# First expert layer of a hybrid decoder block: the cross-part addition moves from VectorE to GpSimd, and the gate tables begin two rounds later

## The chip, the cores and the metric

The kernel runs on one core of a Trainium2 chip. The metric is the device time of one execution in microseconds (us). A profiled execution has a time of its own beside its span, from the first to the last instruction; rows of the trace are from that one execution. The engines are TensorE (PE), VectorE (DVE), ScalarE (ACT), GpSimd (Pool, POOL) and SyncE (SP), each with its own queue of instructions.

## The reference

All is float32, for 256 tokens of width 2048. A GLA mixer and an NSA attention mixer are merged by gates and added to x; then comes the PEER expert layer, which the change touches. Cut to it:

```python
qp = (xt @ w_q).reshape(T, 8, 128)
s1, s2 = scores of each half of qp against 128 sub-keys
v1, i1 = top_k(s1, 16);  v2, i2 = top_k(s2, 16)
vals, flat = top_k(all 256 sums v1 + v2, 16)
experts = e1 * 128 + e2;  gates = softmax(vals)        # 8 heads x 16 picks a token
hid = gelu(einsum('cd,chkd->chk', xc, u_tab[experts]))
out = einsum('chk,chkd->cd', gates * hid, v_tab[experts])
x = x + out;  result = rmsnorm(x, final_g)
```

There are 16384 experts, each with a row of 2048 in u_tab and in v_tab.

## The kernel before, in words

The kernel doesn't gather the picked rows for most tokens. It multiplies all tokens with all experts and weighs the result with a gate table that is zero where an expert was not picked. The first 32 tokens (G) are done by gathering instead; the other 224 (NU) are in the dense path.

**Weight units.** All weights come as 400 units of 128 x 2048 float32 (1 MB). SyncE loads unit n into the raw slot n % 2 (w_raw, RAW = 2, line 284) as soon as both readers of the unit before it in the slot are done. ScalarE copies it to w_hi (hi, line 453), rounded to the form that TensorE takes, and VectorE subtracts to get the rest, w_lo (lo, line 1201: w_lo = w_raw - w_hi, two inputs in SBUF). w_hi and w_lo have four slots (SPLIT), so both engines prepare unit k + 3 (AHEAD) in step k, once TensorE has finished unit k. So a raw slot goes round by load, ScalarE copy, VectorE subtraction.

**First expert layer (function hidden on each engine).** It has 128 units of u_tab in 16 rounds (i = 0 to 15) of 8 units (k = 0 to 7). For each unit TensorE runs 16 chunks of two matmuls into PSUM bank k % 4 (lines 1097 and 1098). The first multiplies w_hi with both parts of the activations h2T, so that the bank holds a main part (columns 0 to 223) and a cross part (224 to 447); the second multiplies w_lo with the main part of the activations and adds to the cross part. The two parts have to be added. Two units make a pair m, and after every odd k:
- ScalarE copies the cross parts of both banks to hs (line 720, 448 elements a partition, semaphore hid_cross);
- VectorE, behind its lo of this step, adds the main parts from PSUM to it (line 1616, hid_summed);
- GpSimd multiplies with the row of RMS factors rs_row (hidden_scale, line 398, hid_scaled);
- ScalarE, one pair later, applies GELU into hst (hidden_out, line 702); after every second pair 448 KB are stored to hid_scratch (line 706). hs has two buffers and hst two halves.

TensorE starts pair m when the addition of pair m - 2 is done, since that frees its two banks (hid_summed, line 1094).

```python
act.activation(hs[:, j % 2, :].rearrange(...), psum[:, 2*(j%2):2*(j%2)+2, NU:2*NU], ACT.Copy)     # 720
dve.tensor_tensor(both, both, psum[:, 2 * q:2 * q + 2, 0:NU], ALU.add)                            # 1616
pool.tensor_tensor(both, both, rs_row[:, None, G:S].to_broadcast([P, 2, NU]), ALU.mult)           # 398
```

**Work woven into the rounds.** In rounds 0 to 7 VectorE also routes: two of the 16 routes a round (8 heads, two token tiles), each cut into parts 0 to 3, one ahead of the lo of each k (route, lines 1486 to 1520). Part 0 begins with the copy s_now (line 1496); part 1 is MAX8, FIND_INDEX8 and MATCH_REPLACE8 on the other key half; part 2 begins with a cast and the addition cand, then the same searches on 256 elements; part 3 is one-hot products, a reduction and small operations. ScalarE gives the exponential (route_exp).

The 14 gate tables, one for 16 tokens each, are built by VectorE (picks_hot: hot1a, line 1533, one instruction with two inputs in SBUF; hot2a, line 1537, 16 instructions), TensorE (table: 16 matmuls, line 1123), ScalarE (table_out: gate_a, line 685) and a store of 1 MB. The constants I_T1, I_T2, I_T3 = 4, 8, 13 say when: rounds 4 to 7 build one table each, beside the routes, and rounds 8 to 12 two each. Round I_T1 first turns the picks of token tile 0 (turn_picks), round I_T2 those of tile 1. In round 13 VectorE computes the indices for the gathers (gather_rows), which wants all tables done. GpSimd, after its scaling of round 13, issues v_load(0): the first load of h_in (line 391) and g_tab (line 393) for the second layer. VectorE needs it in round 15 at k = 4 (weights, line 1589).

**Second expert layer (experts_out).** It has another 128 units, of v_tab, three matmuls of 512 columns on each of 4 x 2 banks a unit (lines 1147 to 1149). Its first products use banks 4 to 7; banks 0 to 3 wait until the last pair of the first layer is out of them. The gathered rows of the first 32 tokens (ring, line 405) are worked off beside it.

The order on each engine's queue is written out by hand. The printed functions follow.

Of the kernel before, what the change touches and what calls it, by code (L numbers as in the profile page):

```python
# [11 lines left out]
ALU = mybir.AluOpType  # L12
ACT = mybir.ActivationFunctionType
# [3 lines left out]
P = 128  # L17
D = 2048
S = 256
# [16 lines left out]
PEER_H, PEER_NK, PEER_DK, TOPK = 8, 128, 128, 16  # L36
# [24 lines left out]
ROUTES = NT * PEER_H  # L61
# [3 lines left out]
NU = S - G  # L65
# [4 lines left out]
U_IT = PEER_NK // 8  # L70


I_T1, I_T2, I_T3 = 4, 8, 13
VB = 4


def hybrid_block(nc, io):

    ctx = ExitStack()
    with ctx:  # L80
# [9 lines left out]
        KB = 1024  # L90
# [13 lines left out]
        AT_W, AT_EVAC, AT_MIX, AT_YN, AT_NSA, AT_X, END = (n * KB - 192 for n in (1, 81, 89, 130, 162, 192, 208))  # L104
# [37 lines left out]
        region(AT_MIX, AT_MIX + 16 * KB, ("sc", [P, ROUTES, 2 * PEER_NK]))  # L142
        region(AT_NSA, AT_NSA + 8 * KB, ("qpT", [P, PEER_H, S]))

        region(AT_MIX + 16 * KB, AT_MIX + 32 * KB, ("hst", [P, 2, 4 * NU]), ("hs", [P, 2, 2 * NU]), ("rs_row", [P, S]), ("rt", [P, 3, ROUTES, TOPK]))
        region(AT_NSA + 16 * KB, AT_X, ("rtT", [P, 3, S]), ("rt16", [P, 3, TB]),
               ("iota", [P, PEER_NK]), ("s_now", [P, 2, PEER_NK]), ("s_cut", [P, 2, PEER_NK]), ("v_top", [P, 2, TOPK]),
               ("i_top", [P, 2, TOPK], U32), ("if_top", [P, 2, TOPK]), ("cand", [P, TOPK, TOPK]), ("cand_cut", [P, TOPK, TOPK]),
# [37 lines left out]
        psum = ctx.enter_context(nc.psum_tensor("psum", [P, 8, NB], F32))  # L186
# [44 lines left out]
        hid_st = sems("hid_stored0", "hid_stored1")  # L231
# [12 lines left out]
        def wait_alone(eng, s, value):  # L244

            eng.wait_ge(s, value)
            eng.nop(nofuse=True)
# [45 lines left out]
        def _(pool):  # L293
# [99 lines left out]
                pool.dma_start(g_tab[:, :, :, :], tab[:, :, ds(i * 2 * VB, 2 * VB), :].rearrange("b p c t -> p b c t")).then_inc(v_in, 16)  # L393

            def hidden_scale(m, q):
                wait_alone(pool, hid_summed, m + 1)
                both = hs[:, q, :].rearrange("p (a t) -> p a t", a=2)
                pool.tensor_tensor(both, both, rs_row[:, None, G:S].to_broadcast([P, 2, NU]), ALU.mult).then_inc(hid_scaled, 1)  # L398

            def gather(n):  # L400
# [41 lines left out]
        def _(act):  # L442
# [252 lines left out]
            def hidden_out(i, j):  # L695

                m, half = i * 4 + j, j // 2
                act.wait_ge(hid_scaled, m + 1)
                if j % 2 == 0 and not (isinstance(i, int) and i == 0):
                    act.wait_ge(hid_st[half], i * 16)  # L700
                o = (j % 2) * 2 * NU
                act.activation(hst[:, half, o:o + 2 * NU], hs[:, j % 2, :], ACT.Gelu_apprx_tanh).then_inc(hid_gelu, 1)
                if j % 2 == 1:
                    act.wait_ge(hid_gelu, m + 1)
                    dst = hid[2 * i + half] if isinstance(i, int) else hid[ds(i * 2 + half, 1), :, :].rearrange("a p n -> p (a n)")
                    act.dma_start(dst, hst[:, half, :]).then_inc(hid_st[half], 16)

            def hidden(i, routes=False, tile=None, one=False, two=False):
                for k in range(8):
                    if k % 4 == 3 and routes:  # L710
                        route_exp(i * 2 + k // 4)
                    hi(i * 8 + (U0 + k + AHEAD), k + AHEAD)
                    if k == 0 and tile is not None:
                        picks_out(tile)
                    if k % 2 == 1:
                        m, j = i * 4 + k // 2, k // 2
                        act.wait_ge(unit_done, i * 8 + (U0 + k + 1))
                        if not (isinstance(i, int) and m < 2):
                            act.wait_ge(hid_gelu, m - 1)
                        act.activation(hs[:, j % 2, :].rearrange("p (a t) -> p a t", a=2), psum[:, 2 * (j % 2):2 * (j % 2) + 2, NU:2 * NU], ACT.Copy).then_inc(hid_cross, 1)  # L720
                        if j:
                            hidden_out(i, j - 1)
                        elif not (isinstance(i, int) and i == 0):
                            hidden_out(i - 1, 3)
                    if k == 6 and one:
                        table_out(i - I_T1)
                    if k % 4 == 3 and two:
                        table_out(i * 2 + (k // 4 - I_T2 - I_T1))
                    if k == 4 and isinstance(i, int) and i == U_IT - 1:
                        weights_upper(0, 0)  # L730
# [44 lines left out]
        def _(pe):  # L775
# [310 lines left out]
            def hidden(i, tile=None, one=False, two=False):  # L1086
                for k in range(8):
                    n = i * 8 + (U0 + k)
                    m = i * 4 + k // 2
                    pe.wait_ge(hi_done, n + 1)  # L1090
                    pe.wait_ge(lo_done, n + 1)
                    if k % 2 == 0 and not (isinstance(i, int) and m < 2):
                        pe.wait_ge(hid_summed, m - 1)
                    s = k % SPLIT
                    for c in range(KC):
                        uh, ul = w_hi[:, s, c * P:(c + 1) * P], w_lo[:, s, c * P:(c + 1) * P]
                        pe.matmul(psum[:, k % 4, 0:2 * NU].rearrange("p (a t) -> p a t", a=2), uh, h2T[:, c, :, G:S], start=c == 0, stop=False, skip_group_check=True)  # L1097
                        ins = pe.matmul(psum[:, k % 4, NU:2 * NU], ul, h2T[:, c, 0, G:S], start=False, stop=c == KC - 1, skip_group_check=True)  # L1098
                    ins.then_inc(unit_done, 1)
                    if k == 0 and tile is not None:  # L1100
                        turn_picks(tile)
                    if k == 5 and one:
                        table(i - I_T1)
                    if k % 4 == 2 and two:
                        table(i * 2 + (k // 4 - I_T2 - I_T1))
# [46 lines left out]
            def experts(i, ks=range(8)):  # L1152
                for k in ks:
                    n = i * 8 + (V0 + k)
                    pe.wait_ge(hi_done, n + 1)
                    pe.wait_ge(lo_done, n + 1)
                    if k % VB == 0:
                        pe.wait_ge(wlow_done, i * 2 + (k // VB + 1))
                    first = isinstance(i, int) and i == 0 and k == 0
                    if first:  # L1160
                        pe.wait_ge(tab_out, NTAB)
                        pe.wait_ge(zero_done, 2)
                    products(k, 1, first)
                    if first:
                        pe.wait_ge(hid_summed, PEER_NK // 2)
                    products(k, 0, first).then_inc(unit_done, 1)

            experts(0)
# [20 lines left out]
        def _(dve):  # L1189
# [404 lines left out]
            def hidden(i, routes=False, one=False, two=False):  # L1594
                for k in range(8):
# [11 lines left out]
                            dve.wait_ge(rt_out, 2)  # L1607
                        picks_hot(tb)
                    lo(i * 8 + (U0 + k + AHEAD), k + AHEAD)
                    if k % 2 == 1:  # L1610

                        m = i * 4 + k // 2
                        q = k // 2 % 2
                        dve.wait_ge(hid_cross, m + 1)
                        both = hs[:, q, :].rearrange("p (a t) -> p a t", a=2)
                        dve.tensor_tensor(both, both, psum[:, 2 * q:2 * q + 2, 0:NU], ALU.add).then_inc(hid_summed, 1)  # L1616
                    if k == 0 and isinstance(i, int) and i == I_T3:
                        gather_rows()
                    if k == 4 and isinstance(i, int) and i == U_IT - 1:
# [129 lines left out]
```

## Time and profile before

| | us |
|---|---|
| median of 3 runs (lowest, highest) | 2471.36 (2461.99, 2473.02) |
| profiled execution, its own time | 2479.34 |
| its span | 2477.7 |
| TensorE busy | 2363.7 (95%) |
| VectorE busy | 1627.0 (66%) |
| ScalarE busy | 1145.8 (46%) |
| GpSimd busy | 355.8 (14%) |
| first expert layer, from about 970 to 1706 in the span | some 736 |

Busy times are sums of one engine's instructions. They overlap, and a high share over the span doesn't say which engine is the bound in a given stage; for that the stages have to be looked at one by one. In this text a round runs from ScalarE's last copy of hs (line 720) in the round before to its last one in this round.

### The profile page before, as it was taken

To read this page: it belongs to the slowest core of one execution; us is meant where nothing else is said; L and a number is where in the kernel's file an instruction comes from. 1 tells how busy PE (TensorE), PEld (TensorE's weight loads), DVE (VectorE), ACT (ScalarE), POOL (GpSimd) and SP (SyncE) were. 2 spreads that over 40 slices of the span, in tenths; PEclk is the share of its full clock that TensorE was granted. 3 is DMA by queue.
4 is the path that set the end of the run, shared out by engine and by line. 5 is a ranking of instruction groups with operands and counts; after the bars stand their busy time and mean duration, and the time that the engine had idled before them with its cause. 6 is when DMAs were issued, how large, how long until landed. Compare 5 with 4: busy or idle time off the path is not lost.

```text
span 2477.7 us, 33973 instructions
## 1 busy us (share of the span) xinstructions
PE 2363.7 (95%) x12326; PEld 2046.0 (83%) x12326; DVE 1627.0 (66%) x2112; ACT 1145.8 (46%) x1072; POOL 355.8 (14%) x284
## 2 busy tenths in 40 slices
PE   7999999999999999998999999998999999899996
PEld 6888888888878889987888999997778787778784
DVE  5545766555645555889888777655666675666675
ACT  5534555454544444555555655544333343333332
POOL 0012323000000001110000111112122221121110
PEclk9999999999999999999999999999999999999998
DMA  7755566444466555665666666667888888788882
GB/s 275 269 195 202 209 213 210 155 152 153 154 244 231 198 189 186 216 219 188 210 213 209 238 250 244 240 242 288 323 316 321 307 324 317 284 298 322 305 303 113
DMA packets 91231, 590.01 MB, mean 238 GB/s; under 512 B 10912, under 2 KB 11168, under 8 KB 28944
## 3 DMA queue, kind: packets, MB, share of 16 engines
q1 hardware_dynamic: 58464, 423.65, 47.7%
q0 software_dynamic: 21744, 123.09, 13.5%
q10 hardware_dynamic: 10944, 42.18, 4.2%
q8 instruction: 54, 0.88, 0.1%
q14 instruction: 25, 0.20, 0.0%
HBM read 543.79 MB, written 44.04 MB: 237 GB/s over the span
## 4 chain that ended last, share of the span: by engine, by line
PE 49%; DMA 17%; DVE 17%; issue 8%; ACT 7%; POOL 0%; DVEq 0%; SPq 0%; ACTq 0%; POOLq 0%
DMA w_raw<-in_w_units 15%; DVE w_lo L1201 9%; PE psum L791 9%; PE psum L793 9%; PE psum L792 9%; ACT w_hi L453 6%; PE psum L1097 6%; PE psum L1098 3%; PE psum L1123 2%; PE psum L1147 1%; PE psum L1149 1%; PE psum L1148 1%; DMA g_tab<-tab_scratch 1%; PE psum L925 1%; DVE h_in L1589 1%
## 5 line engine op out<-in xcount | busy, mean ns | idle before, releaser
L1201 DVE TENSOR_TENSOR w_lo<-w_raw,w_hi 128x2048 fp32r<-128x2048 f32 x400 | 922.3, 2310 | 565.1 <-ACT w_hi L453 551.5
L453 ACT ACTIVATE w_hi<-w_raw 128x2048 fp32r<-128x2048 f32 x400 | 764.8, 1914 | 907.6 <-DMA w_raw<-in_w_units 837.7
L1097 PE MATMUL psum<-h2T,w_hi 128*128 128x448 f32 x2048 | 647.1, 374 | 3.4 <-DVE hs L1616 3.3
L1098 PE MATMUL psum<-h2T,w_lo 128*128 128x224 f32 x2048 | 544.0, 266 | 0.0
L1147 PE MATMUL psum<-w_hi,w_up 128*128 128x512 f32 x1024 | 406.2, 397 | 49.7 <-DVE w_lo L1201 31.1
L1097 PEld LDWEIGHTS psum<-h2T,w_hi 128*128 128x128 f32 x2048 | 384.6, 188 | 35.3 <-issue 3.3
L1148 PE MATMUL psum<-w_lo,w_up 128*128 128x512 f32 x1024 | 403.0, 394 | 0.0
L1149 PE MATMUL psum<-w_hi,w_low 128*128 128x512 f32 x1024 | 402.7, 393 | 0.0
L1098 PEld LDWEIGHTS psum<-h2T,w_lo 128*128 128x128 f32 x2048 | 391.0, 191 | 0.0
L791 PE MATMUL psum<-w_hi,hT_hi 128*128 128x512 f32 x768 | 306.7, 399 | 14.2 <-DVE w_lo L1201 14.2
L793 PE MATMUL psum<-w_hi,hT_lo 128*128 128x512 f32 x768 | 300.8, 392 | 0.0
L792 PE MATMUL psum<-w_lo,hT_hi 128*128 128x512 f32 x768 | 300.5, 391 | 0.0
L1147 PEld LDWEIGHTS psum<-w_hi,w_up 128*128 128x128 f32 x1024 | 195.1, 191 | 99.8 <-issue 53.0
L1149 PEld LDWEIGHTS psum<-w_hi,w_low 128*128 128x128 f32 x1024 | 194.9, 190 | 41.4
L1148 PEld LDWEIGHTS psum<-w_lo,w_up 128*128 128x128 f32 x1024 | 195.3, 191 | 40.3 <-issue 0.2
L398 POOL TENSOR_TENSOR hs<-hs,rs_row 128x448 f32<-128x448 f32 x64 | 92.9, 1452 | 635.1 <-DVE hs L1616 635.1
L791 PEld LDWEIGHTS psum<-w_hi,hT_hi 128*128 128x128 f32 x768 | 145.5, 189 | 44.1 <-issue 15.5
L793 PEld LDWEIGHTS psum<-w_hi,hT_lo 128*128 128x128 f32 x768 | 145.0, 189 | 31.2
L792 PEld LDWEIGHTS psum<-w_lo,hT_hi 128*128 128x128 f32 x768 | 145.4, 189 | 28.8
L405 POOL DMA_INDIRECT ring<-in_u_rows,gidx x32 | 68.0, 2125 | 220.6 <-DVE dots L1572 219.4
L405 POOL DMA_INDIRECT ring<-in_w_units,gidx x32 | 52.9, 1653 | 267.4 <-DVE y_acc L1581 231.3
L735 ACT ACTIVATE w_up<-h_in 128x896 fp32r<-128x896 f32 x32 | 30.5, 954 | 112.2 <-DVE h_in L1589 112.2
(319 smaller groups left out, 2493.5 us busy)
## 6 DMA issues: line engine op xcount, KB each, us to landing
w_raw<-in_w_units SPq DMA_DIRECT2D x400, 1024.0 KB, 5.0
hid_scratch<-hst ACTq DMA_DIRECT2D x32, 448.0 KB, 4.8
tab_scratch<-gate_a ACTq DMA_DIRECT2D x14, 1024.0 KB, 4.9
h_in<-hid_scratch POOLq DMA_DIRECT2D x16, 896.0 KB, 6.7
g_tab<-tab_scratch POOLq DMA_DIRECT2D x16, 896.0 KB, 12.4
proj_scratch<-evac ACTq DMA_DIRECT2D x24, 512.0 KB, 4.5
x_nat<-in_x POOLq DMA_DIRECT2D x2, 2048.0 KB, 9.9
w<-in_w POOLq DMA_DIRECT2D x8, 512.0 KB, 11.4
```

Source lines behind the costliest of these rows:

```text
L398: pool.tensor_tensor(both, both, rs_row[:, None, G:S].to_broadcast([P, 2, NU]), ALU.mult).then_inc(hid_scaled, 1)
L405: pool.indirect_dma_start(ring[:, n % RING, :], None, rows, bass.IndirectOffsetOnAxis(ap=gidx[:, n // GJ, j:j + 1], axis=0)).then_inc(ring ...
L453: act.activation(w_hi[:, s % SPLIT, :], w_raw[:, s % RAW, :], ACT.Copy).then_inc(hi_done, 1)
L791: pe.matmul(out, xh[:, kc0 + c, ts], rh, start=st, stop=False, skip_group_check=True)
L792: pe.matmul(out, xh[:, kc0 + c, ts], rl, start=False, stop=False, skip_group_check=True)
L793: ins = pe.matmul(out, xl[:, kc0 + c, ts], rh, start=False, stop=en, skip_group_check=True)
L1097: pe.matmul(psum[:, k % 4, 0:2 * NU].rearrange("p (a t) -> p a t", a=2), uh, h2T[:, c, :, G:S], start=c == 0, stop=False, skip_group_check ...
L1098: ins = pe.matmul(psum[:, k % 4, NU:2 * NU], ul, h2T[:, c, 0, G:S], start=False, stop=c == KC - 1, skip_group_check=True)
L1147: pe.matmul(out, wh, vh, start=first, stop=False, skip_group_check=True)
L1148: pe.matmul(out, wh, vl, start=False, stop=False, skip_group_check=True)
L1149: ins = pe.matmul(out, wl, vh, start=False, stop=last, skip_group_check=True)
L1201: dve.tensor_tensor(w_lo[:, s % SPLIT, :], w_raw[:, s % RAW, :], w_hi[:, s % SPLIT, :].bitcast(F32), ALU.subtract).then_inc(lo_done, 1)
```

## The change

- I_T1, I_T2, I_T3 go from 4, 8, 13 to 6, 8, 14: rounds 6 and 7 build one table each, rounds 8 to 13 two each; gather_rows moves to round 14, and v_load(0) comes after GpSimd's work for round 14.
- ScalarE's copy takes both parts of both banks, 896 elements a partition instead of 448, into a larger hs.
- VectorE's addition goes. hidden_scale on GpSimd first waits for ScalarE's copy, adds the two parts, waits for its own result, and then scales as before.
- TensorE waits for ScalarE's copy (hid_cross) where it waited for the addition.
- hst is one buffer instead of two, so GELU waits for the store before it; it reads hs with a gap between the parts.

```diff
--- before.py
+++ after.py
@@ -70,7 +70,7 @@
 U_IT = PEER_NK // 8
 
 
-I_T1, I_T2, I_T3 = 4, 8, 13
+I_T1, I_T2, I_T3 = 6, 8, 14
 VB = 4
 
 
@@ -142,7 +142,7 @@
         region(AT_MIX, AT_MIX + 16 * KB, ("sc", [P, ROUTES, 2 * PEER_NK]))
         region(AT_NSA, AT_NSA + 8 * KB, ("qpT", [P, PEER_H, S]))
 
-        region(AT_MIX + 16 * KB, AT_MIX + 32 * KB, ("hst", [P, 2, 4 * NU]), ("hs", [P, 2, 2 * NU]), ("rs_row", [P, S]), ("rt", [P, 3, ROUTES, TOPK]))
+        region(AT_MIX + 16 * KB, AT_MIX + 32 * KB, ("hst", [P, 4 * NU]), ("hs", [P, 2, 2, 2 * NU]), ("rs_row", [P, S]), ("rt", [P, 3, ROUTES, TOPK]))
         region(AT_NSA + 16 * KB, AT_X, ("rtT", [P, 3, S]), ("rt16", [P, 3, TB]),
                ("iota", [P, PEER_NK]), ("s_now", [P, 2, PEER_NK]), ("s_cut", [P, 2, PEER_NK]), ("v_top", [P, 2, TOPK]),
                ("i_top", [P, 2, TOPK], U32), ("if_top", [P, 2, TOPK]), ("cand", [P, TOPK, TOPK]), ("cand_cut", [P, TOPK, TOPK]),
@@ -393,8 +393,10 @@
                 pool.dma_start(g_tab[:, :, :, :], tab[:, :, ds(i * 2 * VB, 2 * VB), :].rearrange("b p c t -> p b c t")).then_inc(v_in, 16)
 
             def hidden_scale(m, q):
+                wait_alone(pool, hid_cross, m + 1)
+                both = hs[:, q, :, 0:NU]
+                pool.tensor_tensor(both, both, hs[:, q, :, NU:2 * NU], ALU.add).then_inc(hid_summed, 1)
                 wait_alone(pool, hid_summed, m + 1)
-                both = hs[:, q, :].rearrange("p (a t) -> p a t", a=2)
                 pool.tensor_tensor(both, both, rs_row[:, None, G:S].to_broadcast([P, 2, NU]), ALU.mult).then_inc(hid_scaled, 1)
 
             def gather(n):
@@ -696,14 +698,16 @@
 
                 m, half = i * 4 + j, j // 2
                 act.wait_ge(hid_scaled, m + 1)
-                if j % 2 == 0 and not (isinstance(i, int) and i == 0):
-                    act.wait_ge(hid_st[half], i * 16)
+                if j == 0 and not (isinstance(i, int) and i == 0):
+                    act.wait_ge(hid_st[1], i * 16)
+                if j == 2:
+                    act.wait_ge(hid_st[0], i * 16 + 16)
                 o = (j % 2) * 2 * NU
-                act.activation(hst[:, half, o:o + 2 * NU], hs[:, j % 2, :], ACT.Gelu_apprx_tanh).then_inc(hid_gelu, 1)
+                act.activation(hst[:, o:o + 2 * NU].rearrange("p (a t) -> p a t", a=2), hs[:, j % 2, :, 0:NU], ACT.Gelu_apprx_tanh).then_inc(hid_gelu, 1)
                 if j % 2 == 1:
                     act.wait_ge(hid_gelu, m + 1)
                     dst = hid[2 * i + half] if isinstance(i, int) else hid[ds(i * 2 + half, 1), :, :].rearrange("a p n -> p (a n)")
-                    act.dma_start(dst, hst[:, half, :]).then_inc(hid_st[half], 16)
+                    act.dma_start(dst, hst[:, :]).then_inc(hid_st[half], 16)
 
             def hidden(i, routes=False, tile=None, one=False, two=False):
                 for k in range(8):
@@ -717,7 +721,7 @@
                         act.wait_ge(unit_done, i * 8 + (U0 + k + 1))
                         if not (isinstance(i, int) and m < 2):
                             act.wait_ge(hid_gelu, m - 1)
-                        act.activation(hs[:, j % 2, :].rearrange("p (a t) -> p a t", a=2), psum[:, 2 * (j % 2):2 * (j % 2) + 2, NU:2 * NU], ACT.Copy).then_inc(hid_cross, 1)
+                        act.activation(hs[:, j % 2, :, :], psum[:, 2 * (j % 2):2 * (j % 2) + 2, 0:2 * NU], ACT.Copy).then_inc(hid_cross, 1)
                         if j:
                             hidden_out(i, j - 1)
                         elif not (isinstance(i, int) and i == 0):
@@ -1090,7 +1094,7 @@
                     pe.wait_ge(hi_done, n + 1)
                     pe.wait_ge(lo_done, n + 1)
                     if k % 2 == 0 and not (isinstance(i, int) and m < 2):
-                        pe.wait_ge(hid_summed, m - 1)
+                        pe.wait_ge(hid_cross, m - 1)
                     s = k % SPLIT
                     for c in range(KC):
                         uh, ul = w_hi[:, s, c * P:(c + 1) * P], w_lo[:, s, c * P:(c + 1) * P]
@@ -1162,7 +1166,7 @@
                         pe.wait_ge(zero_done, 2)
                     products(k, 1, first)
                     if first:
-                        pe.wait_ge(hid_summed, PEER_NK // 2)
+                        pe.wait_ge(hid_cross, PEER_NK // 2)
                     products(k, 0, first).then_inc(unit_done, 1)
 
             experts(0)
@@ -1607,13 +1611,6 @@
                             dve.wait_ge(rt_out, 2)
                         picks_hot(tb)
                     lo(i * 8 + (U0 + k + AHEAD), k + AHEAD)
-                    if k % 2 == 1:
-
-                        m = i * 4 + k // 2
-                        q = k // 2 % 2
-                        dve.wait_ge(hid_cross, m + 1)
-                        both = hs[:, q, :].rearrange("p (a t) -> p a t", a=2)
-                        dve.tensor_tensor(both, both, psum[:, 2 * q:2 * q + 2, 0:NU], ALU.add).then_inc(hid_summed, 1)
                     if k == 0 and isinstance(i, int) and i == I_T3:
                         gather_rows()
                     if k == 4 and isinstance(i, int) and i == U_IT - 1:
```

## Rows read from the trace of the kernel before

**Rows 1.** Windows of rounds 3, 4, 5, 12, 13, 14, 15; columns in the first line

```profile
core 0: us, PE busy (x) PEld busy (x) DVE busy (x) ACT busy (x) POOL busy (x), PEclk, DMA share, GB/s
1095.80:1138.20 42.40, 38.65 (x243) 35.90 (x241) 37.99 (x90) 25.07 (x26) 4.88 (x4) 1.00 0.60 215
1138.20:1189.60 51.40, 44.63 (x272) 42.31 (x273) 46.19 (x113) 28.96 (x27) 4.85 (x4) 0.93 0.59 196
1189.60:1240.60 51.00, 45.50 (x289) 43.23 (x288) 45.08 (x108) 28.57 (x26) 4.89 (x4) 0.93 0.60 205
1482.70:1529.90 47.20, 47.20 (x321) 45.35 (x320) 34.96 (x49) 26.54 (x18) 6.77 (x4) 1.00 0.64 241
1577.20:1619.80 42.60, 42.60 (x273) 40.63 (x272) 22.16 (x28) 22.55 (x18) 6.57 (x4) 1.00 0.70 252
1619.80:1664.20 44.40, 44.40 (x285) 42.34 (x285) 20.46 (x12) 18.86 (x17) 6.46 (x6) 1.00 0.69 249
1664.20:1703.70 39.50, 36.20 (x225) 33.66 (x223) 22.55 (x14) 19.78 (x19) 4.64 (x4) 1.00 0.68 239
```

**Rows 2.** Chain of waits, whole span: start us, us, what

```profile
1283.24 3.82 ACT gate_a L685
...
1568.57 3.58 PE psum L1123 x32
...
1722.17 22.90 DMA g_tab<-tab_scratch
```

**Rows 3.** Timeline of VectorE, round 3: start us, us, instruction

```profile
1098.87 0.61 DVE L1616 TENSOR_TENSOR hs<-hs,psum 128x448 f32<-128x448 f32 x1
1099.40 0.29 DVE L1496 COPY s_now<-sc 128x256 f32 x1
...
1106.29 2.29 DVE L1201 TENSOR_TENSOR w_lo<-w_raw,w_hi 128x2048 fp32r<-128x2048 f32 x1 [0.26 <-ACT w_hi L453]
1108.50 0.61 DVE L1616 TENSOR_TENSOR hs<-hs,psum 128x448 f32<-128x448 f32 x1
...
1118.23 2.29 DVE L1201 TENSOR_TENSOR w_lo<-w_raw,w_hi 128x2048 fp32r<-128x2048 f32 x1
1120.44 0.61 DVE L1616 TENSOR_TENSOR hs<-hs,psum 128x448 f32<-128x448 f32 x1
```

**Rows 4.** Timeline of ScalarE, round 3

```profile
1104.11 1.92 ACT L453 ACTIVATE w_hi<-w_raw 128x2048 fp32r<-128x2048 f32 x1 [3.87 <-DMA w_raw<-in_w_units]
...
1117.07 0.52 ACT L720 ACTIVATE hs<-psum 128x448 f32<-128x448 f32 x1
```

**Rows 5.** Waits, all: engine line <- releaser: us, times, longest

```profile
PE psum L1123 <- DVE hot2a L1537: 20.7, 4, 5.5
...
PE psum L1147 <- DVE hs L1616: 6.3, 1, 6.3
```

**Rows 6.** Groups of ScalarE instructions, by form

```profile
L669 ACT ACTIVATE qpT<-psum 128x1024 f32<-128x1024 f32 x2 | 2.0, 1020 | 3.8 <-PE psum L1051 3.8
```

**Rows 7.** Timeline of GpSimd, rounds 8 and 11

```profile
1369.21 3.31 POOL L398 TENSOR_TENSOR hs<-hs,rs_row 128x448 f32<-128x448 f32 x1 [9.90 <-DVE hs L1616]
...
1484.20 1.16 POOL L398 TENSOR_TENSOR hs<-hs,rs_row 128x448 f32<-128x448 f32 x1 [10.32 <-DVE hs L1616]
```

**Rows 8.** Timeline of VectorE, rounds 8 and 11

```profile
1369.21 2.29 DVE L1533 TENSOR_TENSOR hot1a<-iota,rt 128x2048 f32<-128x2048 f32 x1
1371.42 5.04 DVE L1537 TENSOR_SCALAR hot2a<-iota,rt 128x128 f32<-128x128 f32 x16
...
1484.22 3.29 DVE L1533 TENSOR_TENSOR hot1a<-iota,rt 128x2048 f32<-128x2048 f32 x1
1487.43 4.19 DVE L1537 TENSOR_SCALAR hot2a<-iota,rt 128x128 f32<-128x128 f32 x16
```

**Rows 9.** Timeline of GpSimd, end of round 14

```profile
1667.33 1.16 POOL L398 TENSOR_TENSOR hs<-hs,rs_row 128x448 f32<-128x448 f32 x1 [10.83 <-DVE hs L1616]
```

**Rows 10.** DMA issues, 1600 to 1700 us: KB, us to landing

```profile
g_tab<-tab_scratch POOLq DMA_DIRECT2D x1, 896.0 KB, 14.0
```

**Rows 11.** Timeline of VectorE, round 15

```profile
1690.35 1.08 DVE L1589 TENSOR_TENSOR h_in<-h_in,g_tab 128x896 f32<-128x896 f32 x1
```

## The prediction

> **What bounds the kernel now.** The change touches the first expert layer, so I read the windows of its rounds first [rows 1]. In round 12, with two gate tables, TensorE is busy all 47.2 us: it is the bound. A table holds it 3.58 us [rows 2], so a unit is (47.2 - 2 x 3.58) / 8 = 5.0 us and a round without tables cannot go under 40.0. Round 3, routes only, takes 42.4 with TensorE busy 38.7; rounds 4 and 5, routes and one table, take 51.4 and 51.0 with 45 of TensorE and 45 to 46 of VectorE. So rounds 0 to 7 have another bound.
>
> VectorE's instructions in round 3 [rows 3] show which. From one addition (1098.87) to the one two pairs later (1120.44) is a half of a round, 21.57 us, with hardly a gap: VectorE is the bound. Its only gap is 0.26 us at 1106.29, where the raw slot also comes round: free at 1098.87, loaded and taken up by ScalarE at 1104.11 (5.24 us later), copied in 1.92 [rows 4].
>
> In rounds 4 to 7 TensorE also waits for the one-hot rows, 20.7 us in four waits [rows 5]; the granted clock is 0.93 of 2.4 GHz there, against 1.00 in rounds 3 and 12 [rows 1]. From round 13 TensorE's backlog is worn down by the loop of raw slots; at the start of the second layer it waits 6.3 us for the last addition [rows 5], and the chain then goes through Pool, the last store and the second load of h_in and g_tab [rows 2]. (Pool is GpSimd.)
>
> **The change part by part.** Sums are against the profiled execution, 2479.34 us, which lies 8 us above the median 2471.36 of the three runs.
>
> *Tables leave rounds 4 and 5.* They become rounds like round 3: 2 x 21.57 = 43.1 each. 102.4 - 86.3 = **-16.1**. The wait for the one-hot rows goes with them; next late is VectorE's routing.
>
> *Two tables enter round 13.* TensorE's cost is 2 x 3.58 = 7.2; by the windows, round 13 goes from 42.6 to round 12's 47.2, +4.6. The two ends differ by how much backlog the raw loop then erodes in rounds 14 and 15. I take the middle, **+6.0**. ScalarE's two table copies (3.8 each) and VectorE's one-hot work fit as in rounds 9 to 12.
>
> *The addition leaves VectorE.* Its net cost in the queue is 1099.40 - 1098.87 = 0.53 us. In a half, the first stretch (1098.87 to 1108.50, 9.63) would fall to 9.10, but the raw slot allows no less than 5.24 + 1.92 + 2.21 = 9.37. The second (11.94) falls to 11.41. Together 20.78, against 21.57: -0.79. Twelve halves lie in rounds 0 to 5; the first runs on backlog, so 11: **-8.7**. In rounds 6 and 7, three of four additions a round lie on VectorE's path, the fourth behind ScalarE's table copy [rows 2]: 6 x 0.53 = **-3.2**. From round 8 TensorE hides it: 0.
>
> *ScalarE's copy doubles.* 0.52 us for 448 elements [rows 4], 1.02 for 1024 [rows 6]: 0.92 for 896, so +0.4 a pair, +1.6 of ScalarE in a round where it has 17 us free (round 3: 25.1 busy of 42.4 [rows 1]). It stands behind the weight copy that VectorE needs, so it delays none in rounds 0 to 5: 0 (limit: 0.4 a pair in rounds 14 and 15, 3 us). TensorE's wait for the bank now ends with this copy, which comes before the lower half that TensorE needs as well: 0.
>
> *GpSimd gets a second instruction a pair.* It has time for it (some 1.16 us each) and nobody waits for hs until ScalarE's GELU one pair later. The price is elsewhere. Where a Pool instruction and VectorE's hot1a start together, one stands still: Pool takes 3.31 instead of 1.16, or hot1a 3.29 instead of 2.29 [rows 7, 8]. When Pool had been waiting, it goes next, and the sixteen hot2a take 5.04 instead of 4.19 [rows 8]: VectorE loses 0.85. Before, Pool's one operation started right behind the addition: in rounds 0 to 7 beside the copy s_now or the cand, then MAX8 and its like, and VectorE's half of 21.57 us shows no hold. After, the GpSimd addition is released by ScalarE's copy, which ends about 0.9 us after w_hi, just when VectorE's w_lo (two SBUF inputs, 2.2 us) runs; it queues, goes first when w_lo ends, and holds up what follows.
> - Pair at 1108.50: w_lo starts with w_hi's end, so the addition queues; the cast and cand (two SBUF inputs) behind it lose 0.85.
> - Pair at 1120.44: ScalarE's copy starts at 1117.07, so GpSimd would start at about 1118.1, with w_lo at 1118.23. It may hold w_lo 1.0, or come in behind it (0): VectorE is by then 0.85 later. I take 0.5. The scaling then queues behind w_lo and holds the copy s_now 0.85.
>
> The first stretch becomes 9.10 + 0.85 = 9.95, the second 11.41 + 0.85 + 0.5 = 12.76: 22.71, which is 1.93 above the 20.78. x 11 = **+21.2**. In rounds 6 and 7 the same holds where VectorE is the bound, but part falls beside ScalarE's table copy: +3.0 a round (bounds 0 and 8), **+6.0**. In rounds 8 to 13 TensorE, busy without a gap, hides it; were that cover gone it would be some 4 us a round. In rounds 14 and 15 w_lo is part of the raw loop and may be held: **+1.5** (0 to 4).
>
> The Trainium skill, page "SBUF — State Buffer", section "Who interferes with whom", says that a VectorE instruction with two SBUF inputs, or in a two-port mode, and a GpSimd instruction that reads SBUF exclude each other for a whole instruction, whoever is first. The rows on hot1a and hot2a agree. By that page the copy s_now, in a two-port mode, is held as well; no row here shows a copy held. Without its 0.85 in 11 halves the sum is 9.4 us lower.
>
> *Boundary, moved load, hst.* TensorE's wait for the last copy ends some 2 us sooner than that for the addition, but the chain behind it goes by Pool (now two operations behind w_lo), the store and the load of 22.90 us [rows 2]: **+0.5**. The first v_load moves from round 14 to round 15. Issued at about 1668.5 + 1.2 (Pool's last scaling of round 14 ended at 1668.5 [rows 9]) and 14.0 us to landing [rows 10], it is there at 1684, needed at 1690.35 [rows 11]: 0; if it took 22.9 it would be 2.5 late, and TensorE has units ahead. What it takes from the w_raw transfers (round 14 took 44.4 against 42.6 and 39.5 [rows 1]) moves to round 15. The single hst waits for a store two units old: 0.
>
> **Sum:** -16.1 + 6.0 - 8.7 - 3.2 + 21.2 + 6.0 + 1.5 + 0.5 = **+7.2 us**: 2486.5 for the profiled execution, 2478.6 against the median; I say **2479**.
>
> **The rivals.**
> 1. *Pool's instructions find gaps.* If VectorE is not held, the three port terms and the 0.5 go: -22.0, so 2449. For it: Pool's 64 operations cost VectorE nearly nothing so far. Against: they were released by VectorE itself, behind the w_lo; now ScalarE releases them, under it. Half of the holding gives -8. Faster by more than 0.5%: 0.29.
> 2. *VectorE is held twice at every pair.* Place: w_lo and the first routing step behind it, rounds 0 to 7. If both GpSimd operations of a pair hold VectorE their full 1.0 us, a half costs 4.0 less 0.27 of slack instead of 1.93: +19.8 over 11 halves, and rounds 6 and 7 have 16 instead of 6: +10. 2479 + 30 = 2508. It decides from about 2.5 us of holding a half (I have 2.2). For it: hot1a was held 1.0 with Pool first. Against: behind the first hold comes MAX8, which Pool does not disturb. Chance of slower by more than 0.5%: 0.26.
> 3. *The change does not do what it says,* the moved tables giving nothing as rounds 4 and 5 stay at 51: VectorE's listing gives no reason, since the 4 to 5 us of hot2a and 2.2 of hot1a stand in its queue. It would give +23, 2494, and is inside the 0.26.
>
> **How the numbers follow.** 0.5% is 12.4 us, about what a measurement of this kernel can tell from no change. My case, with 2 or 3 us either way for the moved tables and holding between 1.2 and 2.5 us a half, stays within it: 0.45. The range runs from 2453, near rival 1, to 2494, halfway to rival 2; the likeliest case's own is 2467 to 2490.
>
> **What would show it.** Rounds 4 and 5 at 44 to 46 us instead of 51 (moved tables); rounds 0 to 3 longer, at 44 to 46, with w_lo or s_now above their 2.29 and 0.29 us and Pool operations of over 2 us on hs (held port); rounds 6 and 7 at 51 to 53; round 13 at 47, TensorE without a gap; g_tab's first landing ahead of its use. Rounds 0 to 5 at 41.6 would prove rival 1; at 48 or more, rival 2. Wrong besides: a load of g_tab that stops round 15, or a lower granted clock in rounds 0 to 5 that makes TensorE the bound.

## The result and the profile after

The changed kernel takes 2483.39 us (median of 15 runs, 2476.5 to 2487.82), the kernel before 2472.96 (15 runs, 2461.99 to 2477.12). The ratio is 1.0044, 95% interval 1.0032 to 1.0056: slower by 0.44%, some 10 us, inside the forecast's "same within 0.5%" and 3 us above the forecast of +7. The profiled execution took 2481.25 us. It is only 1.9 us longer than the profiled one of before (2479.34), although ScalarE's last copy of hs comes 8.8 us later in it (1712.46 against 1703.70). What follows that copy took 774 us in the one and 767 in the other, a gain that the medians, 10 us apart, don't show. So whole kernels are compared by their medians, and profiled executions by the rounds of the first expert layer.

The page of the changed kernel (span, busy times, the two groups of GpSimd on hs; columns as in part 5: busy us, mean ns | idle before):

```profile
span 2479.6 us, 33950 instructions
...
PE 2363.7 (95%) x12326; PEld 2043.6 (82%) x12326; DVE 1635.3 (66%) x2048; ACT 1169.9 (47%) x1072; POOL 524.5 (21%) x348
...
L398 POOL TENSOR_TENSOR hs<-hs 128x448 f32<-128x448 f32 x64 | 150.1, 2345 | 485.4 <-ACT hs L724 485.4
...
L400 POOL TENSOR_TENSOR hs<-hs,rs_row 128x448 f32<-128x448 f32 x64 | 93.9, 1468 | 9.2
```

TensorE's busy time is that of before to the tenth, 2363.7 us, so no TensorE work came or went. GpSimd's addition (line 398) takes 2345 ns on average where the scaling of the same size (line 400) takes 1468: it stands still for half of its time. The windows of rounds 3, 4, 5, 6, 12, 13, 14 and 15 (columns as in [rows 1]):

```profile
1100.40:1145.50 45.10, 40.87 (x257) 38.06 (x255) 39.76 (x87) 26.64 (x26) 12.26 (x8) 1.00 0.57 206
1145.50:1190.50 45.00, 40.89 (x257) 38.10 (x256) 40.06 (x86) 26.50 (x25) 12.05 (x8) 1.00 0.58 207
1190.50:1236.40 45.90, 41.68 (x262) 38.88 (x263) 40.60 (x88) 26.56 (x25) 12.21 (x8) 1.00 0.56 203
1236.40:1290.10 53.70, 43.95 (x265) 41.19 (x264) 49.22 (x112) 30.57 (x28) 11.36 (x8) 0.90 0.55 193
1530.90:1578.20 47.30, 47.30 (x322) 45.44 (x321) 34.29 (x45) 28.02 (x18) 17.57 (x8) 1.00 0.65 242
1578.20:1625.50 47.30, 47.30 (x322) 45.43 (x322) 32.77 (x45) 28.08 (x19) 17.79 (x8) 1.00 0.62 238
1625.50:1668.30 42.80, 42.80 (x275) 40.83 (x274) 23.51 (x24) 24.06 (x18) 14.56 (x8) 1.00 0.70 250
1668.30:1712.50 44.20, 40.09 (x251) 37.52 (x249) 20.97 (x10) 21.27 (x19) 16.02 (x10) 0.98 0.70 257
```

Against [rows 1]: rounds 4 and 5 fall from 51.4 and 51.0 to 45.0 and 45.9, with the granted clock back at 1.00; round 3 rises from 42.4 to 45.1, although VectorE lost its additions; round 13 now has two tables, TensorE busy without a gap and 47.3 us as in round 12. Round 6 takes 53.7. VectorE and GpSimd in round 2 of the changed kernel, their timelines over one half of the round (start us, us, instruction):

```profile
1060.93 0.28 DVE L1500 COPY s_now<-sc 128x256 f32 x1
...
1068.02 2.29 DVE L1205 TENSOR_TENSOR w_lo<-w_raw,w_hi 128x2048 fp32r<-128x2048 f32 x1 [0.47 <-ACT w_hi L455]
1070.23 1.14 DVE L1503 CAST if_top<-i_top 128x32 f32<-128x32 uint32 x1
...
1079.77 0.37 DVE L1521 COPY rt<-e 128x32 f32 x1
...
1080.36 1.08 DVE L1524 TENSOR_SCALAR rt<-rexp,rst 128x16 f32 x1
1081.35 2.28 DVE L1205 TENSOR_TENSOR w_lo<-w_raw,w_hi 128x2048 fp32r<-128x2048 f32 x1
1083.55 0.28 DVE L1500 COPY s_now<-sc 128x256 f32 x1
```

```profile
1068.84 2.49 POOL L398 TENSOR_TENSOR hs<-hs 128x448 f32<-128x448 f32 x1 [10.05 <-ACT hs L724]
1071.47 1.25 POOL L400 TENSOR_TENSOR hs<-hs,rs_row 128x448 f32<-128x448 f32 x1
1078.95 1.15 POOL L398 TENSOR_TENSOR hs<-hs 128x448 f32<-128x448 f32 x1 [6.23 <-ACT hs L724]
1080.25 1.15 POOL L400 TENSOR_TENSOR hs<-hs,rs_row 128x448 f32<-128x448 f32 x1
```

From s_now to s_now this half of a round takes 1083.55 - 1060.93 = 22.62 us, against 21.57 in [rows 3]; the forecast worked out 22.71. VectorE is held at two places in it. At 1068.84 GpSimd's addition comes under w_lo (1068.02), takes 2.49 instead of 1.15 us, and goes first when w_lo ends at 1070.3: the cast of 32 elements takes 1.14 instead of 0.17. At 1078.95 the next pair's addition comes ahead of w_lo, in part 3 of the routing: the copy of rt and, under the scaling at 1080.25, the tensor_scalar take 0.37 and 1.08 instead of 0.18 and 0.23. Together 0.97 + 1.04 = 2.0 us. The ten halves of rounds 1 to 5 take 22.5 to 23.0 us, 22.7 in the mean. The cast is held in all ten; at the second place it is the tensor_scalar in seven and the one-hot products (1.72 us instead of 0.76 for the two) in three.

The boundary, in the chain of waits of the changed kernel:

```profile
1713.50 2.39 POOL hs L398
...
1731.40 22.04 DMA g_tab<-tab_scratch
...
1753.54 1.10 DVE h_in L1593
```

As forecast, the addition stands 2.39 us behind a w_lo, and then the load of g_tab decides. From the last copy of hs to VectorE's use of the load it is 1753.54 - 1712.46 = 41.1 us, before 1745.16 - 1703.70 = 41.5: the boundary neither gave nor cost.

### The profile page after: what moved, and what is told of

The parts are those of the page before. It is cut to its first block, busy times and chain, and to the rows that moved or that the text cites. A ratio compares the mean times of both kernels' runs of the same rounds, so it can differ in the third digit from the quotient of the medians.

```text
span 2479.6 us, 33950 instructions
## 1 busy us (share of the span) xinstructions
PE 2363.7 (95%) x12326; PEld 2043.6 (82%) x12326; DVE 1635.3 (66%) x2048; ACT 1169.9 (47%) x1072; POOL 524.5 (21%) x348
## 3 DMA queue, kind: packets, MB, share of 16 engines
q0 software_dynamic: 21744, 123.09, 13.2%
## 4 chain that ended last, share of the span: by engine, by line
PE 52%; DMA 17%; DVE 15%; ACT 7%; issue 7%; POOL 1%; DVEq 0%; SPq 0%; ACTq 0%; POOLq 0%
DMA w_raw<-in_w_units 15%; PE psum L795 8%; DVE w_lo L1205 8%; PE psum L797 8%; PE psum L796 8%; PE psum L1101 8%; ACT w_hi L455 6%; PE psum L1102 4%; PE psum L1127 2%; PE psum L1151 2%; PE psum L1152 2%; PE psum L1153 2%; PE psum L929 1%; DMA g_tab<-tab_scratch 1%; DVE h_in L1593 1%
## 5 line engine op out<-in xcount | busy, mean ns | idle before, releaser
L795 PE MATMUL psum<-w_hi,hT_hi 128*128 128x512 f32 x768 | 306.9, 400 | 12.4 <-DVE w_lo L1205 12.4
L398 POOL TENSOR_TENSOR hs<-hs 128x448 f32<-128x448 f32 x64 | 150.1, 2345 | 485.4 <-ACT hs L724 485.4
L407 POOL DMA_INDIRECT ring<-in_w_units,gidx x32 | 70.1, 2192 | 251.2 <-DVE y_acc L1585 216.3
L400 POOL TENSOR_TENSOR hs<-hs,rs_row 128x448 f32<-128x448 f32 x64 | 93.9, 1468 | 9.2
```

Source lines behind the costliest of these rows:

```text
L398: pool.tensor_tensor(both, both, hs[:, q, :, NU:2 * NU], ALU.add).then_inc(hid_summed, 1)
L407: pool.indirect_dma_start(ring[:, n % RING, :], None, rows, bass.IndirectOffsetOnAxis(ap=gidx[:, n // GJ, j:j + 1], axis=0)).then_inc(ring ...
L795: pe.matmul(out, xh[:, kc0 + c, ts], rh, start=st, stop=False, skip_group_check=True)
```

## The experiments

Nine kernels ran, each timed against the kernel before. Lengths of rounds in us, by the starts of ScalarE's last copy of hs in successive rounds, in the profiled executions (before, changed, and four of the experiments):

| rounds | before | changed | addition alone | tables alone | gated | gated, early tables |
|---|---|---|---|---|---|---|
| 1 to 3, mean | 42.7 | 45.3 | 45.2 | 42.9 | 42.1 | 41.7 |
| 4 and 5, sum | 102.5 | 91.0 | 104.2 | 85.7 | 82.3 | 99.1 |
| 6 and 7, sum | 101.2 | 104.6 | 101.1 | 102.1 | 98.6 | 98.1 |
| 8 to 10, sum | 140.9 | 142.7 | 142.6 | 140.2 | 141.6 | 142.6 |
| 11 and 12, sum | 94.5 | 94.5 | 94.5 | 94.5 | 93.5 | 93.9 |
| 13 to 15, sum | 126.5 | 134.3 | 127.0 | 133.0 | 133.7 | 125.2 |
| whole kernel, ratio | 1 | 1.0044 | 1.0045 | 0.9966 | 0.9929 | 0.9956 |

**The addition alone (e1_sum_only).** The changed kernel with the constants of before.

```diff
-I_T1, I_T2, I_T3 = 6, 8, 14
+I_T1, I_T2, I_T3 = 4, 8, 13
```

> The move of the addition alone, tables as in the kernel before (4, 8, 13). If GpSimd's two operations hold VectorE (my theory), rounds 1 to 3 take 45 us as in the changed kernel, rounds 4 to 7 go from 51 to 53 or 54, round 13 stays at 42 to 43: about +20 us against before, ratio 1.008. If the loss of the change comes from the tables (rival: round 13 and the later load cost more than rounds 4 and 5 give), this kernel is at or under before, ratio 1.000 or less.

Measured: 1.0045 (1.0031 to 1.0058), +11 us (the profile: rounds 1 to 3 at 45.1 to 45.4). The sign and rounds 0 to 3 are as expected; the size is not. Round 4 took 53.3, but rounds 5 to 7 stayed at 51.0, 50.5 and 50.7: in a settled table round the held time, which the trace shows as well, costs nothing on balance. It presumably falls beside waits that such a round has anyway, such as those for ScalarE's table copy; no run took these waits away.

**The tables alone (e2_tables_only).** The kernel before with the new constants.

```diff
-I_T1, I_T2, I_T3 = 4, 8, 13
+I_T1, I_T2, I_T3 = 6, 8, 14
```

> The tables alone begin two rounds later (6, 8, 14), the addition stays on VectorE. By my sum: rounds 4 and 5 from 51 to 43 (-16), round 13 from 42.6 to 47 and the load of g_tab in round 15 (+6): -10 us, ratio 0.996. If the tables' move is what costs, the ratio is over 1.000. Together with the kernel that moves the addition alone it should add up to the change's +10 us, within 3 us, if the parts are independent.

Measured: 0.9966 (0.9951 to 0.998), 8 us faster. Rounds 4 and 5 gave 16.8 (expected 16), rounds 13 to 15 cost 6.5 (expected 6). But the parts don't add up: +4.5 and -3.4 thousandths are +1.1, the change has +4.4. The table shows where most of these 8 us are. With the addition on GpSimd, moving the tables gives 13.2 us in rounds 4 and 5 instead of 16.8 and costs 3.5 in rounds 6 and 7 instead of 0.9. It turns rounds in which the holding was free into routing rounds, in which VectorE bounds and pays for it.

**Without GpSimd's addition (e3_no_add).** The cross part is missing from the hidden activations.

```diff
                 wait_alone(pool, hid_cross, m + 1)
                 both = hs[:, q, :, 0:NU]
-                pool.tensor_tensor(both, both, hs[:, q, :, NU:2 * NU], ALU.add).then_inc(hid_summed, 1)
-                wait_alone(pool, hid_summed, m + 1)
```

> The changed kernel with GpSimd's addition left out: GpSimd scales only the main part, so the cross part is missing from the hidden activations; ScalarE's doubled copy, the tables and all waits stay. Theory of the held VectorE: one of two holds a pair goes, the cast behind w_lo is still held (by the scaling), a half of a round falls from 22.55 to 21.7 us, rounds 1 to 5 from 45.2 to 43.3, total 10 to 12 us under the changed kernel, ratio to before 0.999 to 1.001. Rival, ScalarE's longer copy and the single hst buffer are what costs: no change against the changed kernel, ratio 1.004.

Measured: 1.0015 (0.9999 to 1.0032), 7 us under the changed kernel where 10 to 12 were expected. ScalarE's copy stayed, so it is not the whole cost; but half of the work gave less than half of the loss back (7 of the 19 us that lie between the tables alone and the change). VectorE and GpSimd of this kernel:

```profile
1106.27 0.28 DVE L1498 COPY s_now<-sc 128x256 f32 x1
...
1115.77 1.14 DVE L1501 CAST if_top<-i_top 128x32 f32<-128x32 uint32 x1
...
1128.14 0.29 DVE L1498 COPY s_now<-sc 128x256 f32 x1
...
1145.42 1.72 DVE L1516 TENSOR_TENSOR hot<-hot,if_top 128x256 f32<-128x256 f32 x2
...
1150.81 0.28 DVE L1498 COPY s_now<-sc 128x256 f32 x1
```

```profile
1114.39 2.48 POOL L398 TENSOR_TENSOR hs<-hs,rs_row 128x448 f32<-128x448 f32 x1 [12.07 <-ACT hs L722]
...
1145.56 1.30 POOL L398 TENSOR_TENSOR hs<-hs,rs_row 128x448 f32<-128x448 f32 x1 [6.94 <-ACT hs L722]
```

The one operation left still comes under w_lo and holds the cast, 1.14 instead of 0.17, in every half of rounds 1 to 5. In the other stretch it meets either the reduction (half of 1106.27 to 1128.14, 21.87 us) or the one-hot products with two inputs in SBUF (1145.42: 1.72 instead of 0.76 for two, half of 22.67 us). The long kind is the common one, six of the ten halves. What is held depends on where the instruction comes, more than on how much GpSimd does.

**GpSimd gated by VectorE (e4_gated).** All the work of the changed kernel; in rounds 0 to 7 (GpSimd's loop is split at round 8, and only its first part passes gated=True) GpSimd waits for one more semaphore.

```diff
             def hidden_scale(m, q, gated=False):
                 wait_alone(pool, hid_cross, m + 1)
+                if gated:
+                    wait_alone(pool, port_free, m + 2)
...
                         step(dve.tensor_copy(s_now[:, :, :]...), alone=True)
+                        dve.sem_inc(port_free, 1)
...
                     step(dve.tensor_tensor(cand[:, :, :], ...), alone=True)
+                    dve.sem_inc(port_free, 1)
...
+            dve.sem_inc(port_free, 1)
             hidden(I_T2, two=True)
```

> The changed kernel, but in rounds 0 to 7 GpSimd also waits for a semaphore that VectorE raises right behind s_now (part 0) or cand (part 2), so that both GpSimd operations run beside MAX8 and the searches, which the trace shows undisturbed. Same work on every engine. Theory of the held VectorE: cast, rt copy and tensor_scalar keep 0.17, 0.18 and 0.23 us, a half takes 20.8 to 21.1 us, rounds 1 to 5 take 41.7 to 42.5, total 15 to 20 us under before, ratio 0.992 to 0.994. Rival, the cost is ScalarE's copy or anything else of the same work: ratio 1.004 or more, since the gate only adds a wait.

Measured: 0.9929 (0.9917 to 0.9942), 17.6 us under before and 29 under the changed kernel, by a wait. Its VectorE and GpSimd:

```profile
1092.22 0.23 DVE L1532 TENSOR_SCALAR rt<-rexp,rst 128x16 f32 x1
...
1094.60 0.29 DVE L1506 COPY s_now<-sc 128x256 f32 x1
...
1097.21 2.50 DVE L1211 TENSOR_TENSOR w_lo<-w_raw,w_hi 128x2048 fp32r<-128x2048 f32 x1 [0.28 <-DVE i_top L1500]
...
1104.06 0.17 DVE L1510 CAST if_top<-i_top 128x32 f32<-128x32 uint32 x1
...
1115.52 0.29 DVE L1506 COPY s_now<-sc 128x256 f32 x1
```

```profile
1095.09 1.17 POOL L401 TENSOR_TENSOR hs<-hs 128x448 f32<-128x448 f32 x1 [8.74 <-DVEq L261]
1096.40 1.16 POOL L403 TENSOR_TENSOR hs<-hs,rs_row 128x448 f32<-128x448 f32 x1
```

Tensor_scalar and cast are back at 0.23 and 0.17; only the end of the scaling touches w_lo (2.50 instead of 2.29). The half is 1115.52 - 1094.60 = 20.92 us (20.9 in the mean of rounds 1 to 5), near the 20.78 that the forecast gave for the addition gone and nothing held. The same instructions at other places in time: that settles that what costs in rounds 0 to 7 of the change is VectorE being held, and not GpSimd's, ScalarE's or the loads' own time. From round 8 on nothing is gated, and only 2.7 us of the 29 come from there.

**ScalarE's copy alone (e5_copy_only).** The changed kernel with the addition back on VectorE.

```diff
-                pool.tensor_tensor(both, both, hs[:, q, :, NU:2 * NU], ALU.add).then_inc(hid_summed, 1)
...
+                    if k % 2 == 1:
+                        dve.wait_ge(hid_cross, m + 1)
+                        dve.tensor_tensor(hs[:, q, :, 0:NU], hs[:, q, :, NU:2 * NU], psum[:, 2 * q:2 * q + 2, 0:NU], ALU.add).then_inc(hid_summed, 1)
```

> The changed kernel (tables 6, 8, 14, ScalarE's copy of 896 elements, one hst buffer), but VectorE does the addition again, from the cross part in hs and the main part in PSUM, and GpSimd only scales; TensorE waits for the addition again. So against the kernel that moves only the tables it differs in ScalarE's longer copy and the single hst buffer. My theory: both cost nothing in rounds 0 to 7, up to 3 us in rounds 14 and 15: ratio to before 0.996 to 0.998. Rival, the longer copy is what costs: ratio near 1.004.

Measured: 0.9956 (0.9938 to 0.9973), no worse than the tables alone. The longer copy (0.90 us) and the single hst buffer cost nothing that can be measured in the whole. In the profiled executions rounds 1 to 12 take 550.3 us with them and 551.1 without, rounds 13 to 15 take 135.6 and 133.0; one execution of each can't say whether these 2.6 us are a cost, and the forecast's limit for them was 3.

**A memset for the addition (e6_memset).** The cross part is missing again; GpSimd writes 1504 bytes a partition to an unused place.

```diff
-                pool.tensor_tensor(both, both, hs[:, q, :, NU:2 * NU], ALU.add).then_inc(hid_summed, 1)
+                pool.memset(buf["junk"][:, :].bitcast(mybir.dt.uint8), 0).then_inc(hid_summed, 1)
```

> The changed kernel with GpSimd's addition replaced by a memset of 1504 bytes a partition in an unused place, which writes and reads nothing from SBUF (the cross part is missing from the hidden activations). If only GpSimd instructions that read SBUF exclude VectorE's, w_lo is never late on it, and the memset doesn't wait for w_lo: a half of a round takes 21.8 us as in the kernel without the addition, ratio 1.001, except where the scaling behind it comes at another place. If any GpSimd instruction on SBUF holds VectorE's two-port operations as well, rt copy or tensor_scalar in part 3 are held by the memset and the time is near the changed kernel's, 1.004.

Measured: 1.0001 (0.9986 to 1.0015). GpSimd and VectorE of this kernel:

```profile
1077.55 1.35 POOL L398 MEMSET junk<- 128x1504 uint8 x1 [6.98 <-ACT hs L724]
1079.04 1.15 POOL L400 TENSOR_TENSOR hs<-hs,rs_row 128x448 f32<-128x448 f32 x1
1090.31 1.35 POOL L398 MEMSET junk<- 128x1504 uint8 x1 [10.11 <-ACT hs L724]
```

```profile
1077.62 1.31 DVE L1521 COPY rt<-e 128x32 f32 x1
...
1079.09 1.14 DVE L1524 TENSOR_SCALAR rt<-rexp,rst 128x16 f32 x1 [0.15 <-DVE rst L1523]
...
1089.42 2.29 DVE L1205 TENSOR_TENSOR w_lo<-w_raw,w_hi 128x2048 fp32r<-128x2048 f32 x1 [0.49 <-PE psum L1102]
```

Under w_lo (1089.42) the memset runs at once, in its 1.35 us, and w_lo has its 2.29: here an instruction that only writes and one with two inputs from SBUF don't disturb each other. The copy of rt at 1077.62 takes 1.31 instead of 0.18 under the memset at 1077.55: such a copy is held by it all the same. So both of the expectation's branches happened, each on its kind of instruction, and a half of rounds 1 to 5 took 22.1 to 22.6 us, not 21.8. The Trainium skill, page "SBUF — State Buffer", section "Who interferes with whom", has just this distinction: a VectorE instruction with two inputs in SBUF contends with a GpSimd instruction that reads SBUF and not with one that only writes, while one in a two-port mode, which copy, cast and tensor_scalar can enter, contends with GpSimd without that limit. The trace agrees, for w_lo and for the copy; the tensor_scalar at 1079.09 is held by the scaling.

**A third GpSimd operation (e7_third_op).** It scales the cross part, which nobody reads. The edit puts it between the addition and the scaling, not behind both as the expectation says: line 401 is the new operation, line 402 the scaling.

```diff
+                cross = hs[:, q, :, NU:2 * NU]
+                pool.tensor_tensor(cross, cross, rs_row[:, None, G:S].to_broadcast([P, 2, NU]), ALU.mult)
```

> The changed kernel with a third GpSimd operation a pair behind the other two, which scales the cross part in place (nobody reads it, the output is unchanged). Theory of the held VectorE: behind the short first stretch the third one runs beside MAX8 and costs nothing; behind the other one it queues behind w_lo and holds s_now some 0.85 to 1 us, or holds w_lo. A half becomes 23.4 to 23.6, rounds 1 to 5 take 46.8 to 47.2, total +8 to +12 us on the changed kernel, ratio to before 1.008 to 1.009. Rival, GpSimd's load doesn't matter: 1.004.

Measured: 1.0152 (1.0123 to 1.018), +27 us on the changed kernel, where +8 to +12 were expected. Rounds 1 to 5 grew by 4 us together, less than the expected 8. In the second stretch the expected hold came:

```profile
1058.44 2.28 DVE L1207 TENSOR_TENSOR w_lo<-w_raw,w_hi 128x2048 fp32r<-128x2048 f32 x1
1060.64 1.24 DVE L1502 COPY s_now<-sc 128x256 f32 x1
```

```profile
1058.63 3.09 POOL L401 TENSOR_TENSOR hs<-hs,rs_row 128x448 f32<-128x448 f32 x1
1061.68 1.21 POOL L402 TENSOR_TENSOR hs<-hs,rs_row 128x448 f32<-128x448 f32 x1
```

Now the new operation at 1058.63 waits under w_lo (3.09) and the scaling behind it holds s_now 0.95, the copy that in the changed kernel was never held in rounds 1 to 5. What was not expected is in rounds 9 to 13: they take 50 to 52 us instead of 46 to 47. Their VectorE, here in round 11, and that of the changed kernel in round 12:

```profile
1532.79 3.02 DVE L1539 TENSOR_TENSOR hot1a<-iota,rt 128x2048 f32<-128x2048 f32 x1
1535.73 8.66 DVE L1543 TENSOR_SCALAR hot2a<-iota,rt 128x128 f32<-128x128 f32 x16
```

```profile
1531.66 2.29 DVE L1537 TENSOR_TENSOR hot1a<-iota,rt 128x2048 f32<-128x2048 f32 x1
1533.87 5.87 DVE L1541 TENSOR_SCALAR hot2a<-iota,rt 128x128 f32<-128x128 f32 x16
```

Undisturbed, hot1a takes 2.29 and the sixteen hot2a 4.19. In rounds 9 to 13 of the changed kernel hot1a mostly takes 3.02 as well, and the sixteen hot2a 5.0 to 5.9; with the third operation they take 6.8 to 8.7. Together hot1a and hot2a are held some 8 us a round in rounds 9 to 13, against 3.2 in the changed kernel, and TensorE, there without a gap, stands idle 2 to 4 us a round. The cover of these rounds, where I had costed the holding at nothing, is used up by a third operation a pair.

**Picks copied first (e8_gated_picks).** The gated kernel, with ScalarE's copy of the turned picks ahead of its weight copy.

```diff
+                    if k == 0 and tile is not None:
+                        picks_out(tile)
                     hi(i * 8 + (U0 + k + AHEAD), k + AHEAD)
-                    if k == 0 and tile is not None:
-                        picks_out(tile)
```

> The gated kernel, with ScalarE's copy of the turned picks (rounds 6 and 8) ahead of its weight copy of k = 0 instead of behind it. In the changed kernel VectorE waited 4.9 us for it in round 8, since the weight copy waits for its load. Expected: this wait falls under 2 us, round 8 from 48 to 46 to 47 us, total 1 to 3 us under the gated kernel, ratio to before 0.992.

Measured: 0.9912 (0.9891 to 0.9932). The interval overlaps that of the gated kernel, so no gain is shown, and the mechanism didn't appear: VectorE still waits 3.5 us there, where the gated kernel itself had 2.6, and round 8 takes 49.8 against 48.2. That idea fell.

**Gated with early tables (e9_gated_early).**

```diff
-I_T1, I_T2, I_T3 = 6, 8, 14
+I_T1, I_T2, I_T3 = 4, 8, 13
```

> The gated kernel with the tables as before (4, 8, 13). The moved addition cost +12 us with early tables and +19 with late ones when ungated, since rounds 4 and 5 become routing rounds that VectorE bounds. If so, the gated form gains less with early tables: rounds 0 to 3 give 1 us each, rounds 4 to 7 one to two each, about -6 against before (ratio 0.997 to 0.998), and the later tables on top give the remaining 11 or 12. If the two parts are independent, the gated addition is worth the difference of 0.9929 and 0.9966 in both schedules, and the ratio is 0.996.

Measured: 0.9956 (0.9942 to 0.9971). The gated addition gives 4.4 thousandths with early tables and 3.7 with late ones, within the intervals the same: with next to nothing held the two parts are independent, which was the other case of the expectation. The kernel came out some 5 us faster than I expected of early tables; rounds 4 to 7 gave 6.5 us, at the upper end of "one to two each".

## Why the prediction was right

- *Tables leave rounds 4 and 5* (-16.1): -16.8 by the tables alone. *Two tables enter round 13, the load moves* (+6.0): +6.5 over rounds 13 to 15.
- *Addition gone, VectorE held in rounds 0 to 5* (-8.7 + 21.2 = +12.5): right in size, a half of 22.62 (22.7 in the mean) against 22.71, and 20.92 against 20.78 without the holding; over rounds 1 to 5 the change takes 12.4 us more than the tables alone. The first step of it was right in place (the cast behind w_lo, 0.97 for my 0.85). The second was not: I had put 0.5 on w_lo and 0.85 on s_now behind it; in fact both operations came ahead of w_lo and held the copy of rt and the tensor_scalar, 1.04 together, and s_now was free; a held s_now came only with the third operation (0.95). Two errors, which nearly cancel. GpSimd's addition starts 2.4 us ahead of w_lo there (1078.95 and 1081.35), where I had put them 0.1 apart. ScalarE isn't held, so its copy came early against a VectorE that the held cast had set back by 0.97; the hold itself set w_lo back by 1.04 more. That the places came out otherwise and the sum did not is in part luck.
- *Rounds 6 and 7* (-3.2 + 6.0 = +2.8): +2.5 between the tables alone and the change, but nearly all in the first table round: round 6 +2.1, round 7 +0.4; and with early tables rounds 5 to 7 show none. "+3.0 a round" of holding was not wrong by the sum but is no property of every table round.
- *Rounds 8 to 13 hidden* (0): TensorE has no gap in rounds 11 to 13; VectorE is held there some 3.2 us a round (what hot1a and hot2a take above the 2.29 and 4.19 of [rows 8]). But the kernel before held them 1.8 us a round too, beside 2.1 for its four additions: "Pool's 64 operations cost VectorE nearly nothing so far" was true of the routing rounds only, and the change left VectorE with no more to do here. The third operation, with 8 us, shows where the cover ends. Not in my sum: rounds 8 to 10 took 1.8 us more, the larger part of the 3 us by which the forecast was short. In round 8 VectorE waited 4.9 us for ScalarE's copy of the turned picks, before 1.7. The two experiments that keep the addition on VectorE (tables alone, copy alone) wait 1.7 and 2.1 us, all others 2.6 to 4.8, so it goes with the moved addition; by what way I tried to settle with one kernel and didn't.
- *ScalarE's copy, hst* (0): none found. *Rounds 14 and 15* (+1.5): rounds 13 to 15 took 1.3 us more than with the tables alone, but w_lo, which I had thought would be held, took 1.3 us in all above its 2.29 in the changed kernel and 1.9 with the tables alone. So this time isn't shown to be holding. *Boundary* (+0.5): -0.4 in the profiled executions.

Of the rivals, the first (GpSimd's instructions find gaps, 2449) is what the gated kernel makes true, 0.9929 or 2454; the change lacks the order for it. The second (held twice at each pair) is refuted in the change, with 2.0 us a half where it began at 2.5, and a third operation a pair made a kernel slower by 1.5%, for a good part in rounds that I hadn't named. The third fell with the tables alone. One slip in the first rival: half of the holding gives -7 by the terms of the sum, not -8; nothing rests on it.

## What to carry to other kernels

Taking 0.53 us from a bounding VectorE by giving GpSimd a 1.15 us instruction can lose time, if what releases that instruction (here ScalarE's copy) lets it come under or just ahead of VectorE's two-input, copy or cast instructions: price the holding, not GpSimd's own time. Look in the trace for VectorE instructions that run undisturbed beside GpSimd (here MAX8 and the searches) and let VectorE release GpSimd at the start of such a run; one more wait turned +0.44% into -0.71%. And run the parts of a change alone: a good one and a bad one hid in a net of nearly nothing here, and they didn't add up.

## What the runs showed of the hardware that was not expected

- An instruction of 32 elements that costs 0.17 us loses as much as a large one: the cast takes 1.14 us (0.97 more), as long as GpSimd's 1.15, and hot1a 0.7 to 1.0 more.
- A memset on GpSimd beside w_lo disturbs neither, while a GpSimd addition under such a w_lo takes 2.49 us instead of 1.15; a copy of 32 elements is held by either (1.31 us under the memset, 0.37 under the end of an addition, instead of 0.18).
- Taking away one of two GpSimd operations gave 7 us, adding a third cost 27: the cost is not in proportion to the work.
